# Tiles of x loaded between the modulation weights, u three groups behind the turns, and two weight copies on GpSimd

### Which function is being tuned?

```python
mod = (silu_c @ ada_w[l] + ada_b[l]).reshape(x.shape[0], N_MOD, 1, D_MODEL)      # D_MODEL = 1024
h_lat = modulate(rms_norm(x, norm_mix_g[l]), mod[:, 0], mod[:, 1])               # x * (1 + scale) + shift
h_ctx = modulate(rms_norm(ctx, norm_mix_g[l]), mod_c[0], mod_c[1])
z_lat = h_lat @ w_in                                      # g: first D_RNN = 1280 columns, u: the others
u_lat, u_ctx = centred_dwconv(...)                        # 4 taps
la, b = rglru_coeffs(u, w_a[d], b_a[d], w_x[d], b_x[d], lam[d])    # sigmoids of block-diagonal products
y_lat = y_lat + diag_scan(exp(la), b, h_end, reverse)     # for both directions d
out_lat = (gelu(g_lat) * y_lat) @ w_out
x = x + mod[:, 2] * out_lat
h = modulate(rms_norm(x, norm_ffn_g[l]), mod[:, 3], mod[:, 4])
x = x + mod[:, 5] * expert_choice_ffn(h, router_w[l], exp_w_gate[l], exp_w_up[l], exp_w_down[l])
return rms_norm(x, final_g)
```

### What does the change do?

The small vectors are loaded by ScalarE's queue instead of SyncE's. Four tiles of x and u's first weights are loaded ahead of the last two modulation weights, and g's behind the context. The first four turned groups stand before the last modulation product, squares and normalisations are done two tiles at a time between the modulated groups, `hf` has eight buffers instead of four, and the u product follows three groups behind the turns. GpSimd copies two projection weight chunks instead of four, with y's ninth block between them; ScalarE copies the other three. VectorE's low halves are reordered, and TensorE takes blocks 0 to 3 of both first tiles with their low halves before the later blocks. Left out of the diff: the renumbered counters of later norms.

```diff
     ada1 = [place(f"ada_buf{k}", [P, 4, HALF], F32, 8 * k) for k in range(KD)]
     mod_rows = place("mod_rows", [P, HALF], F32, 186)
     junk = place("junk", [P, D], F32, 191)
-    NH = 4
+    NH = 8
     hf = place("hf", [P, NH, HALF], F32, 110)
 
     SM = 205
...
 
         @block.sync
         def _(sp):
-            for dst, row, src, n in small:
-                sp.dma_start(dst[row:row + n, :], src).then_inc(sem["small_loaded"], 16)
-
             def load_ada1(k):
                 sp.dma_start(ada1[k][:].rearrange("p j f -> p (j f)"), ada_v[:, k, 0:2 * D]).then_inc(ada_loaded[k], 16)
 
...
                     k = 2 * ((n - 1) % (N_ADA // 2)) + s
                     sp.dma_start(ada_piece[s][:].rearrange("p (a b) f -> p a (b f)", a=2), part[:, k]).then_inc(piece_loaded[s], 16)
 
-            for k in range(KD):
+            for k in range(KD - 2):
                 load_ada1(k)
-                if k % 2:
-                    load_x(k // 2)
+            for t in range(4):
+                load_x(t)
             load_u(0)
+            for k in range(KD - 2, KD):
+                load_ada1(k)
             for t in range(4, NT):
                 load_x(t)
-            load_g(0)
             for t in range(NT, NT + NCT):
                 load_x(t)
+            load_g(0)
             load_gate(0)
             sp.wait_ge(sem["zeros_ready"], 2)
             sp.wait_ge(sem["vec_turned"], 1)
...
             nc.gpsimd.memset(router[:], 0.0).then_inc(sem["router_ready"], 1)
             pool.wait_ge(sem["g_done"], NB)
             pool.wait_ge(sem["scan_done"], 2 * (NB - 1))
-            for i in range(4):
+            for i in range(2):
+                if i == 1:
+                    pool.wait_ge(sem["y_done"], NB - 1)
+                    pool.wait_ge(sem["y_stored"], 32 * (NB - 2))
+                    pool.wait_ge(sem["y_h_ready"], NB - 2)
+                    nc.gpsimd.tensor_scalar(y_h[:], y[:], 1.0, 0.0, ALU.mult, ALU.add).then_inc(sem["y_h_ready"], 1)
                 pool.wait_ge(wo_loaded[i], 16)
                 nc.gpsimd.tensor_scalar(act_h[:, 2 * i * D:(2 * i + 2) * D], wo_raw[i][:], 1.0, 0.0, ALU.mult, ALU.add
                                         ).then_inc(sem["wo_h_ready"], 1)
...
             def copy(dst, src):
                 return nc.scalar.activation(dst, src, ACT.Identity)
 
+            for dst, row, src, n in small:
+                act.dma_start(dst[row:row + n, :], src).then_inc(sem["small_loaded"], 16)
+
             act.wait_ge(sem["vec_ready"], 1)
             act.wait_ge(sem["zeros_ready"], 1)
             nc.scalar.activation(silu_pad[:, :, 0:2], vec1[:, V_C:V_END].rearrange("p (b k) -> p k b", b=2), ACT.Silu).then_inc(sem["silu_ready"], 1)
...
 
             act.wait_ge(sem["softplus_step"], 2)
             nc.scalar.activation(soft[:, 2, :], soft[:, 1, :], ACT.Exp, scale=-1.0).then_inc(sem["exp_done"], 1)
-            for t in range(NT + NCT):
-                if t == 4:
-
-                    split_u(0)
+            def square(t):
                 act.wait_ge(x_loaded[t], 16)
                 nc.scalar.activation(junk[:], xbuf[:, t, :], ACT.Square, accum_out=stat[:, 0, t:t + 1]).then_inc(sem["squares_done"], 1)
                 act.wait_ge(sem["squares_done"], t + 1)
-                if t % 4 == 3 or t == NT + NCT - 1:
-                    lo = t - t % 4
-                    act.wait_ge(sem["ident_ready"], 2)
-                    nc.scalar.activation(stat[:, 1, lo:t + 1], stat[:, 0, lo:t + 1], ACT.Sqrt, scale=1.0 / D,
-                                         bias=eps[:]).then_inc(sem["rms_done"], 1)
-            act.wait_ge(sem["mod_col_ready"], 3)
-            for n, (g, k) in enumerate(groups):
-                lo, w = SEGS[g]
+
+            def root(lo, hi):
+                act.wait_ge(sem["ident_ready"], 2)
+                nc.scalar.activation(stat[:, 1, lo:hi], stat[:, 0, lo:hi], ACT.Sqrt, scale=1.0 / D,
+                                     bias=eps[:]).then_inc(sem["rms_done"], 1)
+
+            def modulate(n):
+                g, k = groups[n]
+                w = SEGS[g][1]
                 b = 1 if g == 2 else 0
+                if n == 0:
+                    act.wait_ge(sem["mod_col_ready"], 3)
                 act.wait_ge(sem["x_turned"], n + 1)
                 if n >= NH:
                     act.wait_ge(sem["hT_l_ready"], n - NH + 1)
                 nc.scalar.activation(hf[:, n % NH, 0:w], bank(4 + n % 4)[:, 0:w], ACT.Identity, scale=scale1[:, b, k:k + 1],
                                      bias=mod_col[:, b, k:k + 1]).then_inc(sem["hf_ready"], 1)
 
+            for lo in (0, 2):
+                square(lo)
+                square(lo + 1)
+                root(lo, lo + 2)
+            split_u(0)
+            square(4)
+            modulate(0)
+            modulate(1)
+            square(5)
+            root(4, 6)
+            modulate(2)
+            modulate(3)
+            square(6)
+            modulate(4)
+            square(7)
+            root(6, 8)
+            for n in range(5, KD):
+                modulate(n)
+            square(8)
+            square(9)
+            root(8, 10)
+            for n in range(KD, 2 * KD + 2):
+                modulate(n)
             split_g(0)
+            modulate(2 * KD + 2)
             split_gate(0)
+            for n in range(2 * KD + 3, len(groups)):
+                modulate(n)
 
             def mixer_block(n):
                 slot = n % 2
...
                     nc.scalar.activation(r_d[d][:], a_d[d][:], ACT.Square).then_inc(sem["q_done"], 1)
                 if n == NB - 1:
                     roots(n)
-                    high_y(n - 1)
+                    for i in range(2, NB // 2):
+                        act.wait_ge(wo_loaded[i], 16)
+                        copy(act_h[:, 2 * i * D:(2 * i + 2) * D], wo_raw[i][:]).then_inc(sem["wo_h_last"], 1)
                 act.wait_ge(sem["g_done"], n + 1)
                 wait_past(act, sem["y_l_ready"], n)
                 nc.scalar.activation(y[:], psum[:, 3:5, :].rearrange("p b f -> p (b f)"),
...
 
             for n in range(NB):
                 mixer_block(n)
-            act.wait_ge(wo_loaded[NB // 2 - 1], 16)
-            copy(act_h[:, (NB - 2) * D:NB * D], wo_raw[NB // 2 - 1][:]).then_inc(sem["wo_h_last"], 1)
-
             high_y(NB - 1)
 
             def norm2(t):
...
                 dve.wait_ge(sem["wg_h_ready"], n + 1)
                 v.tensor_tensor(wg_l[:], g_raw[:], wg_h[:].bitcast(F32), ALU.subtract).then_inc(sem["wg_l_ready"], 1)
 
-            normed(0, 4, 0)
+            normed(0, 2, 0)
+            normed(2, 4, 1)
+            split_u(0)
             dve.wait_ge(sem["mod_turned"], 1)
             v.tensor_copy(mod_rows[:], bank(0)).then_inc(sem["vec_ready"], 1)
             dve.wait_ge(sem["mod_turned"], 2)
...
             for b in range(2):
                 v.scalar_tensor_tensor(scale1[:, b, :], mod_col[:, b, KD:2 * KD], 1.0, vec1[:, V_NM:V_NM + KD],
                                        ALU.add, ALU.mult).then_inc(sem["mod_col_ready"], 1)
-            split_u(0)
-            normed(4, 8, 1)
             dve.wait_ge(sem["mod_col_ready"], 3)
             for n, (g, k) in enumerate(groups):
                 lo, w = SEGS[g]
                 dve.wait_ge(sem["hT_h_ready"], n + 1)
                 v.tensor_tensor(hT_l[:, k, lo:lo + w], hf[:, n % NH, 0:w], hT_h[:, k, lo:lo + w].bitcast(F32),
                                 ALU.subtract).then_inc(sem["hT_l_ready"], 1)
-                if n == 3:
-                    normed(8, 10, 2)
-
-            split_g(0)
-            split_gate(0)
+                if n == 1:
+                    normed(4, 6, 2)
+                elif n == 4:
+                    normed(6, 8, 3)
+                elif n == KD:
+                    normed(8, 10, 4)
+                elif n == 2 * KD + 3:
+                    split_g(0)
+                elif n == 2 * KD + 5:
+                    split_gate(0)
 
             def mixer_block(n):
                 slot = n % 2
...
                 if 0 < n < NB - 1:
                     low_y(n - 1)
                 if n == NB - 1:
-                    wo_low(0)
+                    low_y(n - 1)
                 for d in range(2):
                     dve.wait_ge(sem["t_done"], n * 2 + d + 1)
                     dve.wait_ge(sem["q_done"], n * 2 + d + 1)
                     v.scalar_tensor_tensor(t_d[d][:], r_d[d][:], 1.0, t_d[d][:], ALU.add, ALU.mult).then_inc(sem["w_done"], 1)
                     if n == NB - 1:
-                        wo_low(1 + d)
+                        wo_low(d)
 
             def wo_low(i):
-                if i < NB // 2 - 1:
+                if i < 2:
                     dve.wait_ge(sem["wo_h_ready"], i + 1)
                 else:
-                    dve.wait_ge(sem["wo_h_last"], 1)
+                    dve.wait_ge(sem["wo_h_last"], i - 1)
                 cols = slice(2 * i * D, (2 * i + 2) * D)
```

(133 more changed lines are left out.)

### What did one profiled run look like?

One profiled execution on the slowest core, in us unless ns is written; L12 is line 12 of the kernel. 1 busy time (PEld: TensorE's weight loads), 2 busy tenths in 40 slices (PEclk: granted clock), 3 DMA queues, 4 the chain that ended last, 5 costly groups with the idle time before them and its releaser, 6 DMA issues.

```text
span 1701.1 us, 21949 instructions
## 1 busy us (share of the span) xinstructions
PE 1627.8 (96%) x7915; PEld 1335.4 (79%) x7915; DVE 1388.9 (82%) x1106; ACT 1205.3 (71%) x1088; POOL 217.0 (13%) x154
## 2 busy tenths in 40 slices
PE   4899999997999889999999999999999999999995
PEld 1788788886787768888888888888888888888884
DVE  2777888789524799889888898998888989888896
ACT  3688878886213267778777777787778777877774
POOL 0400000003002210210201202102012021020010
PEclk7999999999999989999999999999999999999998
DMA  9324443433748469999999999999999999999995
GB/s 348 99 81 130 152 140 110 144 124 107 254 156 349 186 246 391 377 368 408 374 386 396 366 405 379 364 411 371 389 390 364 405 382 367 404 371 395 379 367 208
DMA packets 107655, 512.08 MB, mean 301 GB/s; under 512 B 11434, under 2 KB 37704, under 8 KB 56400
## 3 DMA queue, kind: packets, MB, share of 16 engines
q1 hardware_dynamic: 99968, 483.39, 73.0%
q0 software_dynamic: 7632, 27.92, 5.8%
HBM read 479.76 MB, written 31.52 MB: 301 GB/s over the span
## 4 chain that ended last, share of the span: by engine, by line
PE 86%; DVE 8%; SPq 2%; ACT 2%; issue 1%; DMA 0%; POOL 0%; ACTq 0%; DVEq 0%; POOLq 0%
PE psum L1579 14%; PE psum L1571 14%; PE psum L1573 14%; PE psum L1627 6%; PE psum L1625 6%; PE psum L1632 6%; PE psum L1308 6%; PE psum L1309 5%; PE psum L1310 5%; PE psum L1612 2%; PE psum L1416 2%; PE psum L1417 2%; PE psum L1418 2%; SPq L304 1%; DVE act_l L908 1%
## 5 line engine op out<-in xcount | busy, mean ns | idle before, releaser
L1195 DVE TENSOR_TENSOR part_l<-raw,part_h 128x2048 fp32r<-128x2048 f32 x381 | 849.7, 2285 | 58.1 <-ACT part_h L585 57.1
L585 ACT ACTIVATE part_h<-raw 128x2048 fp32r<-128x2048 f32 x384 | 720.8, 1917 | 163.8 <-PE psum L1579 93.0
L1571 PE MATMUL psum<-part_h,xgT_h 128*128 128x512 f32 x1024 | 285.2, 395 | 1.5 <-DVE xgT_l L1256 1.2
L1579 PE MATMUL psum<-part_l,xgT_h 128*128 128x512 f32 x1024 | 281.0, 391 | 0.6 <-DVE part_l L1195 0.5
L1573 PE MATMUL psum<-part_h,xgT_l 128*128 128x512 f32 x1024 | 280.3, 391 | 0.0
L1579 PEld LDWEIGHTS psum<-part_l,xgT_h 128*128 128x128 f32 x1024 | 192.6, 188 | 42.3 <-DVE part_l L1195 1.8
L1573 PEld LDWEIGHTS psum<-part_h,xgT_l 128*128 128x128 f32 x1024 | 193.0, 188 | 40.8
L1571 PEld LDWEIGHTS psum<-part_h,xgT_h 128*128 128x128 f32 x1024 | 189.9, 189 | 38.3 <-DVE xgT_l L1256 1.4
L1625 PE MATMUL psum<-part_h,hidT_h 128*128 128x512 f32 x512 | 157.9, 390 | 1.4 <-DVE hidT_l L1207 1.4
L1627 PE MATMUL psum<-part_h,hidT_l 128*128 128x512 f32 x512 | 157.7, 389 | 0.0
L1632 PE MATMUL psum<-part_l,hidT_h 128*128 128x512 f32 x512 | 136.9, 389 | 0.0
(11 more groups left out here) (268 smaller groups left out, 2224.7 us busy)
## 6 DMA issues: line engine op xcount, KB each, us to landing
raw<-in_exp_w_gate_dram SPq DMA_DIRECT2D x128, 1024.0 KB, 6.9
raw<-in_exp_w_up_dram SPq DMA_DIRECT2D x128, 1024.0 KB, 6.6
raw<-in_exp_w_down_dram SPq DMA_DIRECT2D x128, 1024.0 KB, 9.2
ada_piece<-in_ada_w_dram SPq DMA_DIRECT2D x16, 1024.0 KB, 6.5
ada_buf<-in_ada_w_dram SPq DMA_DIRECT2D x8, 1024.0 KB, 13.0
u_raw<-in_a_w_in_dram SPq DMA_DIRECT2D x10, 512.0 KB, 3.8
g_raw<-in_a_w_in_dram SPq DMA_DIRECT2D x10, 512.0 KB, 8.6
y_scr<-y_h POOLq DMA_DIRECT2D x10, 512.0 KB, 3.8
```

The costliest lines, as they stand in the source:

```text
L585: return nc.scalar.activation(dst, src, ACT.Identity)
L1195: v.tensor_tensor(part_l[slot][:], raw[slot][:], part_h[high][:].bitcast(F32), ALU.subtract).then_inc(sem["part_l_ready"], 1)
L1571: mm(dst, xgT_h[slot][:, i, :], wh[:, f, :], start=(i == 0), stop=False)
L1579: last = mm(dst, xgT_h[slot][:, i, :], wl[:, f, :], start=False, stop=(i == CHUNKS - 1))
```

### How long did it take before?

| what | value |
|---|---|
| measured, median of three (lowest to highest) | 1702.85 us (1702.68 to 1703.05) |
| the profiled execution's own time, and its span | 1702.8 us, 1701.1 us |
| busy share of the span: TensorE / VectorE / ScalarE / GpSimd | 96% / 82% / 71% / 13% |
| mean granted clock of TensorE | 0.983 |
| TensorE busy, 60 to 384 us (the mixer blocks) | 322.57 of 324.00 us |
| VectorE busy, 392 to 432 us (around the first projection) | 39.83 of 40.00 us |
| TensorE busy, 392 to 432 us | 27.08 of 40.00 us |

### What happened to the run time?

About level: a run takes 0.29% less time than it did.

The kernel after takes 1697.47 us (median of 12 executions, 1695.08 to 1701.50), the one before 1702.88 us beside it (1701.33 to 1704.56). The ratio is 0.9971, with a 95% interval of 0.9963 to 0.9980: 5.4 us by the medians, where 9 were forecast. The profiled execution took 1697.27 us, 5.53 us less than the one before.

A forecast was written before the change was run, and what follows sets the result against it. VectorE's subtracts were taken to pace the start before g, with TensorE busy for nearly all of 60 to 384 us, and y's way through memory to hold the second tile pair. 1702.85 - 6 - 3 = 1693.8 us, range 1689.5 to 1698.5.

The forecast's parts named there:

- Projection: First projection: fewer GpSimd copies and moved low halves bring y's last halves and the second tile pair 3 us forward.
- Start: Kernel start: first subtract at 37.2 us, 25.8 us of VectorE work, 2 of stalls, g at about 65: 6 us gained.
- The rival that was named: Start: in-order queues hold normalisations between groups, TensorE stalls at half clock, g 6 us later, about 1706 us; slower 0.05.

### Why was the prediction right in direction and total range, and wrong in its two terms?

**The measured gain comes from the first projection.** 5.4 us were gained (1702.88 to 1697.47; 1693.8 had been forecast, in a range of 1689.5 to 1698.5). With the projection's part of the diff alone the kernel took 1698.82 us, 4.2 less than before (ratio 0.9975, 0.9966 to 0.9985); with the start's part alone 1700.92 us, 2.1 less (ratio 0.9993, 0.9984 to 1.0002, so not separated from nothing). The forecast had it the other way round: 6 us from the start, 3 from the projection. That the total still lies in the range is partly luck: with the 3 us forecast for the projection and the 0.76 that the start handed on in the profiled execution, the time would have been about 1699.1 us, an estimate from these numbers, and outside it.

**Projection: mechanism right, term too small.** Named were GpSimd's copies, which stretch the VectorE instructions beside them (4.00 us for a subtract that takes 2.28 alone), and the wait of the second tile pair for y's way through memory. Both are there: with the projection's part alone, but four copies on GpSimd again, two VectorE instructions grew by 1.70 and 1.71 us, y's last low half came 3.42 us later and the kernel took 1703.3 us, no less than before. The 3 us were mis-sized: the second pair began 4.83 us earlier with the projection's part alone, which its durations add up to. The two products of the gates and the first low half lost 1.69 + 0.85 + 1.72 us (3.17 to 1.48, 3.17 to 2.32, 4.00 to 2.28), and the forecast named only the last of these. One low half (2.28) fewer stands ahead of y's last, and y's moved low half costs 1.70 more beside a copy (1.21 to 2.91): 4.84.

On this the Trainium skill, page "SBUF — State Buffer", section "Who interferes with whom", states that a VectorE instruction with two inputs in SBUF contends with a GpSimd instruction that reads SBUF, and that the ports they share are an exclusive lock. The trace agrees where a single copy can be followed, here in the kernel with the projection's part alone:

```profile
398.56 3.13 POOL L507 TENSOR_SCALAR act_h<-wo_raw 128x2048 fp32r<-128x2048 f32 x1
```

```profile
399.85 2.91 DVE L1017 TENSOR_TENSOR y_l<-y,y_h 128x1024 fp32r<-128x1024 f32 x1
```

The copy ends at 401.69, the subtract 1.07 us later at 402.76; alone it takes 1.21 to 1.22.

**TensorE's new order was needed, which the forecast did not say.** It took the wait for y's way through memory to hide what TensorE does behind the last low half. But before, that wait was only 0.24 us long (438.89): TensorE had stood 7.75 us for a low half, then ran at a granted clock of 0.60 from 424 to 432 us, and was done just 0.24 us ahead of y. In the timeline before:

```profile
427.98 3.78 PE L1439 MATMUL psum<-act_l,yt_first_h 128*128 128x512 f32 x8 [7.75 <-DVE act_l L972]
```

So TensorE had to be done earlier too. Three copies on ScalarE come late, at 408 to 414 us, because they follow ScalarE's roots of the last block. With the old order of matmuls TensorE stood 7.2 us for the first of them, and the kernel took 1703.43 us although y was as early as in the new order. Take either out, the moved copies or TensorE's order, and none of the 4.2 us can be measured.

**Start: this is the step that failed.** It said that the first subtract would begin at 37.2 us, that VectorE would then need 25.8 us of work and 2 of stalls, and that g would start at 65. The first subtract came at 38.44 (1.24 us late), VectorE's work was 24.35 us (1.45 less), its stalls 5.39 (3.39 more), and u's products behind the last subtract, which had no term, took 1.23 (68.18 to 69.41): together the 4.41 us by which g, at 69.41, was late. The stalls are the largest miss.

The sum priced one engine. In that chain TensorE has as much work (24.08 us) as VectorE, and every group passes from TensorE through ScalarE, GpSimd and VectorE back to TensorE, all of them in order. VectorE lost 1.89 us of its 5.39 between 46.49 and 54.94 us, where ScalarE squares the context tiles ahead of the ninth group, and 3.43 between 54.94 and 64.29, where TensorE was busy for all of 9.35 us. TensorE in turn had waited 7.8 us in seven pieces for `act_l`. Putting u eight groups behind the turns instead of three removed those waits, but 7.1 us of waits for `hf` and scaled tiles came instead, all ahead of 46.65 us. From there TensorE was busy for all of the 20.12 us up to the last subtract, which ended only 1.41 us earlier. Leaving the context tiles unscaled brought it 2.95 us forward: 2.02 of VectorE's saved work, 0.34 of an earlier first subtract, and only 0.59 of stalls; TensorE was then busy without a gap for the 11.02 us from 47.39. So neither the three groups nor the place of the squares is the one cause: what is left once either is removed is a stretch in which TensorE's own work sets the pace and VectorE waits, ahead of which TensorE had stood idle. How much ScalarE's copies of g's and the gates' weights add, between 60.26 and 64.29 us, was not isolated.

**The rival that was named came in part.** It had in-order queues holding normalisations between the groups and TensorE stalling at half clock, for about 1706 us. The stalls came; the half clock came, but not on each stall. In the profiled execution the granted clock was 0.59 and 0.55 over 40 to 44 us, where VectorE was busy all the time, and 1.00 over 44 to 66 in spite of the stalls there. It was 0.50 from 68 to 70 us, and g's lead of 1.59 us shrank to 0.76. With the start's part alone this last stretch ran at 1.00, and 2.44 us were handed on; 1.38 us of the difference came with the lower clock. The way to "slower" was too dear by far: even with these losses the start was not slower than before.

### What carries over to other kernels?

When two engines in a chain have near the same work, ask for each stretch which of them is busy, and do not price the chain by the longer one alone: 24.35 us of VectorE and 24.08 of TensorE took 29.74. Moving copies from GpSimd to another engine pays by the VectorE time beside them, here up to 1.7 us for each instruction, but only if the consumer's order follows the new producer's times; check who asks for the first moved piece, and when. To see which half of a two-part change works, run each half alone before explaining the sum.

### What was not expected of the hardware?

Ten small loads moved to a second DMA queue came later, not earlier. TensorE's first instruction waits for all of them; from the timelines of the kernel before and then after:

```profile
5.83 0.46 PE L1315 MATMUL psum<-ident,rows 118*128 118x118 f32 x1 [5.83 <-DMA rows<-in_a_conv_w_dram]
```

```profile
12.97 0.46 PE L1352 MATMUL psum<-ident,rows 118*128 118x118 f32 x1 [12.97 <-DMA rows<-in_a_conv_w_dram]
```

The last of them was issued at 4.87 us on ScalarE's queue instead of 4.16 on SyncE's, while megabyte loads were already under way, and came 7.1 us later. In this trace it cost nothing: TensorE worked off the modulation weights that had landed and then still stood 5.95 us for the next one, which the chain of waits follows, until 28.36.

The time of the kernel after follows the mean granted clock from one execution to the next: its 12 executions lie between 1695.08 us at 0.986 and 1701.50 at 0.981.
